# The first stage of an encoder layer: LayerNorm's scale and bias spread by TensorE, and the value projections moved beside the transposes

### What is the reference?

```python
def layer_norm(x, g, b):
    mu = jnp.mean(xf, axis=-1, keepdims=True)
    var = jnp.mean(jnp.square(xf - mu), axis=-1, keepdims=True)
    return (xf - mu) * lax.rsqrt(var + LN_EPS) * g + b
...
x = layer_norm(x, ln_emb_g, ln_emb_b)          # x: (8, 2048, 1024)
proj = x @ w_in[l]
na_q, na_k, na_v, hg_q, hg_i, hg_og, hg_ff, hg_fb, mem_q, gates = jnp.split(proj, ...)
y_na = neighbourhood_attention(na_q, na_k, na_v, na_rpb[l])    # 8 heads of 64
y_hg = hgrn2_bidirectional(...)                # gated linear recurrence, both directions
y_mem = memory_attention(mem_q, mem, w_mem_kv[l])
merged = sigmoid(g_na) * (y_na @ w_na) + sigmoid(g_hg) * (y_hg @ w_hg) + sigmoid(g_mem) * (y_mem @ w_mem)
x = layer_norm(ALPHA * x + merged @ w_out[l], ln1_g[l], ln1_b[l])
h = jnp.square(jax.nn.relu(x @ w_ff1[l]))
x = layer_norm(ALPHA * x + h @ w_ff2[l], ln2_g[l], ln2_b[l])
```

### What was edited?

The scale and the bias are loaded as two rows on one partition. TensorE multiplies each half row by a column of ones, which puts it on all partitions of a PSUM bank, and ScalarE copies the four banks to gbuf and bbuf. In the order of the groups, the value projection of tile 4(tb+1)+k stands right behind the transposes of that tile, among the query and key groups of block tb; eight groups instead of twelve are left for the stretch after the last of these. ScalarE evicts a transposed tile ahead of the next tile's square root, not behind it.

```diff
+        rowgb = A.at(RC + 20 * KB + 16 * KB + 8 * KB, [1, 2, D], F32)
+        rowone = A.at(RC + 20 * KB + 16 * KB + 4 * KB, [1, 128], F32)
...
         for i in range(4):
             start_order += [("t", i), ("p", 0, 8 + i)]
-        for r in range(8):
-            start_order.append(("p", 0, r))
-            if r % 2 == 1:
-                start_order.append(("t", 4 + r // 2))
-        for tb in range(1, 4):
-            for r in range(12):
+        for tb in range(4):
+            for r in range(8):
                 start_order.append(("p", tb, r))
-                if r % 3 == 2 and tb < 3:
-                    start_order.append(("t", 4 * tb + 4 + r // 3))
+                if r % 2 == 1 and tb < 3:
+                    start_order += [("t", 4 * tb + 4 + r // 2), ("p", tb + 1, 8 + r // 2)]
...
-        mix_order, start_order = start_order[-12:], start_order[:-12]
+        mix_order, start_order = start_order[-8:], start_order[:-8]
         mix_order = mix_order[:3] + [x for u, p in enumerate(mix_order[3:]) for x in (p, ("u", u))]
-        mix_order += [("u", u) for u in range(9, NU)]
+        mix_order += [("u", u) for u in range(5, NU)]
...
                 if i == 0:
+                    for r in range(2):
+                        sp.dma(rowgb[:, r, :], lnp_d[r:r + 1, :], d_row)
                     sp.dma(ident, ident_d, d_id)
-                    sp.dma(gbuf, lnp_d[0:1, :].to_broadcast([128, D]), d_gb)
-                    sp.dma(bbuf, lnp_d[1:2, :].to_broadcast([128, D]), d_gb)
...
+            pool.go(e.memset(rowone, 1.0), g_row)
...
+            pe.wait_ge(d_row, 32)
+            pe.wait_ge(g_row, 1)
+            for k in range(4):
+                pe.go(e.matmul(out=bank(k), lhsT=rowone, rhs=rowgb[:, k // 2, (k % 2) * 512:(k % 2) * 512 + 512], start=True,
+                               stop=True), p_gb)
...
+            for k in range(4):
+                act.wait_ge(p_gb, k + 1)
+                copy((gbuf, bbuf)[k // 2][:, (k % 2) * 512:(k % 2) * 512 + 512], bank(k), a_gb)
             ln0_sqrt(0)
             for x in start_order:
                 if x[0] == "t":
+                    x0_evict(x[1])
                     if x[1] + 1 < NT:
                         ln0_sqrt(x[1] + 1)
-                    x0_evict(x[1])
...
-                dve.wait_ge(d_gb, 32)
+                dve.wait_ge(a_gb, 2)
                 dve.go(e.scalar_tensor_tensor(out=x, in0=x, scalar=st[:, 0:1], in1=gbuf, op0=ALU.subtract, op1=ALU.mult),
                        v_g0)
...
+                dve.wait_ge(a_gb, 4)
```

More of the change, by code:

```diff
@@ L335, in build_program @@
         d_id, v_g0, v_x0 = sem("d_id"), sem("v_g0"), sem("v_x0")
+        d_row, g_row, p_gb, a_gb = sem("d_row"), sem("g_row"), sem("p_gb"), sem("a_gb")
         v_st0, v_ag0, a_sq0, v_rc0, v_nm0 = (sem(n) for n in ("v_st0", "v_ag0", "a_sq0", "v_rc0", "v_nm0"))
@@ L396, in na_bank @@
         def na_bank(g):
-            return g % 6 if g < 36 else 4 + g % 2
+            return g % 6 if g < 40 else 4 + g % 2
         def na_scores(u):
-            return pp[u % 2 if u < 12 else u % 3]
+            return pp[u % 2 if u < 8 else u % 3]
         na_heads = [(hb, h, j) for hb in range(4) for j in range(NT) for h in (2 * hb, 2 * hb + 1)]
@@ L708, in na_proj @@
                 pe.wait_ge(d_wna[r // 4], 16)
-                pe.wait_ge(a_nae, g - 5 if g < 38 else g - 1)
+                pe.wait_ge(a_gb, 4)
+                pe.wait_ge(a_nae, g - 5 if g < 42 else g - 1)
                 for kc in range(8):
@@ L733, in scores @@
                 bk = na_scores(u)
-                pe.wait_ge(a_nae, 48 if chunks[-1] >= 12 or u >= 12 else 12 * (chunks[-1] // 4 + 1))
-                pe.wait_ge(a_nae, 36)
-                pe.wait_ge(a_pT, u - 1 if u < 15 else u - 2)
+                pe.wait_ge(a_nae, 48 if u >= 8 else 1 + max(na_group(tb, r) for tb in range(chunks[-1] // 4 + 1) for r in range(12)))
+                pe.wait_ge(a_nae, 40)
+                pe.wait_ge(a_pT, u - 1 if u < 11 else u - 2)
                 pe.wait_ge(g_bias, 5 * (h + 1))
@@ L1255, in act_program @@
             mem_evict(7)
-            act.wait_ge(d_gb, 64)
+            act.wait_ge(d_gb, 32)
             for t in (gbuf, bbuf):
```

### Where does the old version spend its time?

The page is one execution under the profiler, slowest core; times in us unless marked ns, Lnnn a source line. Parts: engine busy times, 40 slices in busy tenths (PEclk is TensorE's granted clock), DMA queues, the critical chain, the costliest instruction groups (busy, mean ns, idle before and its releaser), DMA issues.

```text
span 1408.7 us, 19019 instructions; the slowest of 8 cores (1398.6 to 1408.7 us)
## 1 busy us (share of the span) xinstructions
PE 1264.3 (90%) x7608; PEld 609.9 (43%) x7608; DVE 784.5 (56%) x1275; ACT 531.4 (38%) x930; POOL 270.7 (19%) x244
## 2 busy tenths in 40 slices
PE   0898999988686869899999999798999999999996
PEld 0444555443333334454444444344444444444442
DVE  1861111157585865254544454898637466463798
ACT  0444777565656563472222222343130211203100
POOL 0007151014151424014444443000000000000000
PEclk9999999999898989999999999999999999999998
DMA  9521004011010143185333341803342322130122
GB/s 192 174 65 40 14 28 61 1 16 23 8 23 9 16 87 64 24 175 99 64 87 70 64 94 32 193 1 59 61 60 30 50 41 30 30 60 1 45 90 105
DMA packets 43080, 84.09 MB, mean 60 GB/s; under 512 B 2672, under 2 KB 25584, under 8 KB 41968
## 3 DMA queue, kind: packets, MB, share of 16 engines
q0 software_dynamic: 30480, 39.85, 19.4%
q1 hardware_dynamic: 12512, 43.03, 9.3%
HBM read 110.66 MB, written 12.06 MB: 87 GB/s over the span
## 4 chain that ended last, share of the span: by engine, by line
PE 67%; DVE 18%; ACT 6%; DMA 4%; issue 4%; POOL 1%; SPq 0%; DVEq 0%; POOLq 0%; ACTq 0%
PE pp L1036 15%; PE pp L997 12%; PE pp L1047 10%; PE pp L1002 6%; PE pp L820 4%; DVE big L1306 4%; PE pp L743 3%; ACT big L1057 3%; DVE big L1498 3%; PE pp L712 3%; PE pp L740 2%; PE pp L817 2%; PE pp L755 2%; DMA big<-x 2%; PE pp L716 2%
## 5 line engine op out<-in xcount | busy, mean ns | idle before, releaser
L1057 ACT ACTIVATE big<-pp 128x512 f32<-128x512 f32 (+4 forms) x610 | 387.6, 652 | 658.2 <-PE pp L1036 266.4
L1306 DVE TENSOR_TENSOR big<-pp,big 128x512 f32<-128x512 f32 (+2 forms) x496 | 321.0, 655 | 329.0 <-ACT big L1057 131.3
L1036 PE MATMUL pp<-big 128*128 128x512 bf16 x1024 | 225.4, 381 | 0.0
L1047 PE MATMUL pp<-big 128*128 128x512 bf16 x1024 | 222.3, 379 | 0.0
L997 PE MATMUL pp<-big 128*128 128x512 bf16 x768 | 181.4, 379 | 1.2 <-ACT big L1057 1.2
L1047 PEld LDWEIGHTS pp<-big 128*128 128x128 bf16 x1024 | 100.2, 98 | 120.9 <-issue 0.2
L1036 PEld LDWEIGHTS pp<-big 128*128 128x128 bf16 x1024 | 100.1, 98 | 119.0 <-issue 1.6
L820 PE MATMUL pp<-big 128*128 128x512 bf16 x512 | 128.6, 402 | 7.2 <-ACT big L1057 7.2
L997 PEld LDWEIGHTS pp<-big 128*128 128x128 bf16 x768 | 75.1, 98 | 91.8 <-issue 1.4
L1002 PE MATMUL pp<-big 128*128 128x512 bf16 x384 | 98.5, 379 | 0.0
L630 POOL TENSOR_TENSOR big<-big 128x512 bf16<-128x512 f32 (+1 forms) x64 | 79.0, 1255 | 58.1 <-DVE big L1401 58.0
(11 more groups left out here) (104 smaller groups left out, 1226.3 us busy)
## 6 DMA issues: line engine op xcount, KB each, us to landing
big<-x SPq DMA_DIRECT2D x32, 512.0 KB, 5.1
big<-w_ff POOLq DMA_DIRECT2D x16, 1024.0 KB, 9.4
y<-big SPq DMA_DIRECT2D x23, 512.0 KB, 2.7
big<-w_mg POOLq DMA_DIRECT2D x8, 768.0 KB, 9.3
big<-lnp SPq DMA_DIRECT2D x8, 512.0 KB, 13.2
big<-w_hgs POOLq DMA_DIRECT2D x16, 256.0 KB, 5.8
big<-nab SPq DMA_DIRECT2D x8, 448.0 KB, 3.9
big<-y SPq DMA_DIRECT2D x7, 512.0 KB, 16.9
```

Of the source, the lines that this page charges most:

```text
L1036: pe.go(e.matmul(out=bk, lhsT=w1[g % 2][:, kc, fb * 128:(fb + 1) * 128], rhs=x1T[:, kc, tb * 512:(tb + 1) * 512], start=(kc == 0), stop=(k ...
L1047: pe.go(e.matmul(out=bk, lhsT=hT[g_ % 3][:, fb, i * 128:(i + 1) * 128], rhs=w2[g_ % 3][:, fb, hf * 512:(hf + 1) * 512], start=(g_ == g and ...
L1057: act.go(e.activation(out=out, in_=in_, func=func, scale=scale), s)
L1306: dve.go(e.tensor_tensor(out=out, in0=in0, in1=in1, op=op), s)
```

### What were the times without the change?

| what | value |
|---|---|
| time, median of 3 runs | 1410.45 us (1409.7 to 1546.64) |
| the profiled execution: time, span | 1409.88 us, 1408.7 us |
| TensorE matmuls busy | 1264.3 us (90%) |
| VectorE, ScalarE, GpSimd busy | 56%, 38%, 19% |
| 10 to 20 us: TensorE and VectorE busy; DMA | 0.00 and 0.00 us; 188 GB/s, share 1.00 |
| 40 to 50 us: TensorE, VectorE busy | 6.16, 9.35 us |
| 140 to 200 us: TensorE, ScalarE busy | 59.89, 45.01 of 60 us |
| TensorE's projections of queries and keys (L712) waiting for ScalarE, to 130 us | 4.6 us |
| TensorE's attention units (L740) waiting for GpSimd's tables, to 130 us | 2.4 us |

### What was expected?

Until 115 us the kernel was taken as bound first by loads, then by TensorE. Losses of 13.5 + 8 + 15 + 0.5 = 37 us against 46.2 gave a gain of about 9 to 10 us: 1401 us, range 1393 to 1410.

### What happened to the run time?

Change in run time: -0.74%.

The changed kernel takes 1400.92 us (median; the kernel before beside it 1411.0 us). The ratio is 0.9926, with an interval from 0.9903 to 0.9948: about 10 us faster, within 2%. The profiled execution took 1400.38 us, its span is 1399.3 us (before 1409.88 and 1408.7). Some executions of either kernel show a lower granted clock on one die or both and take up to 11% longer (1546.64 and 1561.44 us here); the ratios are those of the others, and where a profiled execution was slowed on one die, its trace is read on a core of the other.

The account below looks back on a forecast made before the run.

Parts of the forecast that it names:

- The buffers at about 12 us, the first tile normalized at 14 us, the first transposes at 13.5 us: At the kernel's start, rows, four small matmuls and four 0.6 us evictions replace the broadcasts; 13.5 us lost in the sum.
- VectorE paces the first four tiles at 4.2 us each, 17 us with 8.7 us of work: Over the first four tiles TensorE waits on VectorE's pace: 17 us holding 8.7 us of TensorE work, 8 us lost.
- Twelve waits of about 1.2 us: From the fifth tile on, each value projection waits for its own tile's eviction on ScalarE: 12 times, 15 us.
- The wait for the attention's tables falls from 2.4 to about 0.5 us: Before the second attention unit, TensorE's wait for the bias tables shrinks from 2.4 us to about 0.5 us.
- The sum of 37 us lost, against 46.2 us: TensorE's losses up to the second attention unit: 13.5 + 8 + 15 + 0.5 = 37 us against 46.2 before.
- The later stages pass it on: After the first stage, the later stages, bound by TensorE, should pass on the gain of about 9 to 10 us.
- The least certain point, when tiles two to four land: Early loads: 3 MB of weights share 188 GB/s with the tiles; the sum stands if they come 5 us apart or less.
- The way to the other side: Weights take most of the load rate, fourth tile at 38 us, twelve waits nearer 2 us: 1414 us; no chance given.

### Why was the prediction right?

**The main cause.** The LayerNorm scale and bias, and the second tile of rows behind them in the same queue, arrive early. As two broadcast loads of 512 KB each they were on chip at 28.3 us; as two rows spread by TensorE they are ready at 13.1 us, and TensorE's first transposes start at 15.1 us, not 31.0 us. The second tile is there at 15.6 us, not 33.5 us, and the first value projection starts at 17.4 us, not 36.4 us. With this part alone the kernel took 1393.92 us, 16 us less than before (ratio 0.9884). The prediction named only the scale and bias as what TensorE waited for. This part also brought a late identity matrix, which held the weight loads back (the last point below). The new order of the groups, as written, is a loss: alone it took 1418.26 us, 8 us more than before (ratio 1.0055), since each value projection right behind its tile's transposes waits for ScalarE. With one other group put between the two the kernel took 1382.01 us, against 1400.92 us as changed. What was not tried is to keep the broadcasts and hold the weight loads back: the weights took 74% of the DMA engines' time from 15 to 28 us, while the broadcasts came in.

The prediction had 1401 us, a gain of 9 to 10 us; measured was 1400.92 us. Step by step:

- **The buffers at about 12 us, the first tile normalized at 14 us, the first transposes at 13.5 us.** This term was too small by 1.6 us. The four small matmuls took 7.16 us together, ScalarE's last copy ended at 13.06 us, the tile was ready at 14.83 us, and the transposes began at 15.12 us. What released them was not the tile but the identity matrix, which landed at 13.9 us and still had to be cast by GpSimd. The prediction also gave the sum 13.5 us where its own text had the tile at 14.
- **VectorE paces the first four tiles at 4.2 us each, 17 us with 8.7 us of work.** Measured: from the first transposes at 15.12 us to the end of the fourth value projection at 32.10 us, 17.0 us. The size came out by luck. VectorE had the first tile ready at 14.8 us and the fourth at 28.4 us, three paces and not four, 13.6 us with 0.8 us of waiting for a load; the other 3.6 us are the fourth tile's transposes, eviction and value projection, which the prediction did not name.
- **Twelve waits of about 1.2 us.** Measured: eleven of 1.25 us and one of 1.46 us, 15.2 us in all. They were real: with a group between the transposes and the value projection they vanished, and the second attention unit started 16.1 us earlier.
- **The wait for the attention's tables falls from 2.4 to about 0.5 us.** Measured: 0.66 us.
- **The sum of 37 us lost, against 46.2 us.** With the measured terms it is 15.1 + 8.3 + 15.2 + 0.7 = 39.3 us (8.3 is 17.0 less 8.7), which would make the gain 6.9 us. But the second unit came 2.0 us earlier with four groups (6.9 us) less behind it, 8.9 us. The rest was an omission on the other side: in the kernel before, the first eight value matmuls took 3.57 us and not 1.90, and the first two sets of transposes 1.03 and 0.90 us and not 0.61, some 2.4 us that the prediction counted as work. After the change the first eight value matmuls take 3.57 us as well, but they fall where TensorE waits for VectorE anyway: VectorE's second and third tile are 4.4 us apart instead of 4.2, so about 0.2 us of them shows. Two errors of about 2 us cancelled; the total was nearer than its terms.
- **The later stages pass it on.** They did. The first projection of the HGRN2 stage began, in each kernel on one core of its trace, at these times:

| kernel | first HGRN2 projection, us | time, us |
|---|---|---|
| before | 263.0 | 1411.0, 1410.08 |
| new order alone, broadcasts kept | 272.1 | 1418.26 |
| as changed, ScalarE's square root ahead of the eviction | 256.7 | 1404.36 |
| as changed | 252.0 | 1400.92 |
| rows through TensorE alone, old order | 245.2 | 1393.92 |
| as changed, value projection one group later | 235.9 | 1382.01 |

  The spread at 260 us is 36.2 us and at the end 36.25 us: what the first stage saves is found at the end, to within 2 us in each kernel.

- **The least certain point, when tiles two to four land.** They landed in time: VectorE waited 0.82 us for the second tile, and not for a load again until the fourth was done. The way to the other side that was named, a fourth tile at 38 us and waits near 2 us, did not come: its transposes began at 28.46 us. The prediction named the doubt but not what decided it, so this was luck. GpSimd issues the second and third weight block only behind the identity, which came late, so from 13 to 19 us the tiles had the DMA engines nearly alone (2.02 MB, almost four tiles). From 20 to 28 us, with the weights beside them, the tiles' queue moved 0.53 MB, one tile in 8 us. An estimate from that: with the identity on time, tiles two to four would have come about 8 us apart until the weights were in, not 4.2, and part of the gain would have gone. No run tried it.

### What carries over to other kernels?

A constant that every partition needs is loaded as one row and spread on chip, if the first stage waits for it; what such a change is worth is the wait of the engine that it holds up and of the loads queued behind it, not the bytes (1 MB of 84 here). When one engine writes what another turns around before the next step may read it, put a piece of independent work between: the same groups in another order were worth 18 us here. A change of two parts that gains should be timed part by part, since one may pay for the other.

### What did the runs show of the hardware that was not expected?

**Two queues on the DMA engines took turns, one packet each, and the packets of the weights took the longest.** The x tiles, the scale and bias and the identity are in SyncE's queue (q1), the weights in GpSimd's (q0). The kernel before moved only 188 GB/s between 10 and 20 us although its DMA engines were always busy. The DMA view after, first from 6 to 10 us (the first weight block and the identity), then from 15 to 18 us, when the second weight block is not yet moving, then from 20 to 28 us, with weights and tiles together (queue, kind: packets, MB, share of 16 engines):

```profile
DMA packets 132, 0.61 MB, mean 151 GB/s; under 512 B 0, under 2 KB 62, under 8 KB 62
q0 software_dynamic: 70, 0.57, 96.8%
q1 hardware_dynamic: 62, 0.03, 6.6%
...
DMA packets 270, 0.98 MB, mean 326 GB/s; under 512 B 31, under 2 KB 31, under 8 KB 270
q1 hardware_dynamic: 270, 0.98, 101.1%
...
DMA packets 285, 1.54 MB, mean 193 GB/s; under 512 B 32, under 2 KB 32, under 8 KB 161
q0 software_dynamic: 139, 1.02, 70.7%
q1 hardware_dynamic: 146, 0.53, 28.4%
```

The same view of the kernel before, from 15 to 28 us, while VectorE waits for the broadcasts:

```profile
DMA packets 403, 2.26 MB, mean 174 GB/s; under 512 B 36, under 2 KB 36, under 8 KB 219
q0 software_dynamic: 200, 1.51, 74.1%
q1 hardware_dynamic: 203, 0.75, 25.1%
```

The tiles alone run at 326 GB/s. The weights, with 97% of the engines' time, run at 151. While both queues have work their packet counts are nearly equal: 139 and 146, 200 and 203. The Trainium skill, in "DMA: Bandwidth & Descriptors", section "Queues, rings and completion order", says that an engine takes turns between the queues it has work for, a packet at a time. These counts agree. So SyncE's queue got one packet of 3.7 KB for each weight packet of 7.5 KB and moved 0.75 MB in 13 us. An estimate from these rows: alone, at 326 GB/s, the 1 MB of the broadcasts would take some 3 us. The broadcasts were late because of the weights beside them more than by their own bytes. Why a weight packet takes so long is not shown.

**The identity came later although less was loaded.** Its 64 KB landed 11.7 us after their issue, against 3.6 us before. It was issued at 2.15 us, behind the two rows of 4 KB, instead of 1.48 us. The weights' first packets move from about 4 us on. Before, the identity was mostly ahead of them: 105 of its 128 packets of 0.5 KB had moved by 4.5 us, the rest by 5 us. After, its packets moved only from 6 us on, and met them: from 6 to 10 us, in the first three lines above, SyncE's queue moved 62 packets with only 0.03 MB, about one small packet for each weight packet. Why they did not start before 6 us is not shown. Taking turns by packet is hard on a load of small packets. The late identity held up the first transposes by about 0.3 us, but also the issue of the second and third weight block, from 5.4 to 14.9 us, since GpSimd casts the identity first. That is what gave the x tiles some six undisturbed microseconds.

**The small matmuls of one row are not small.** Four of 1 x 128 by 1 x 512 in f32, which the trace lists as eight, took 7.16 us, 1.79 us each, though they multiply a single row; a bf16 one of 128 x 128 by 128 x 512 takes 0.216 us in the steady rhythm (1.73 us for eight). The first eight value matmuls are slow too: 3.57 us, 0.446 us each, against 1.90 us later. The Trainium skill says in "FP8 and Floating Point Precision", section "TensorE Precision Notes", that true FP32 takes four passes through the array. Four times 0.446 us is 1.78 us, which agrees with the 1.79 us if these four matmuls ran at the slow pace. The slow matmuls are the first of each kernel, while TensorE still stands idle between its groups: one value projection of 3.57 us in the kernel before, three of 3.57 to 3.60 us with the new order and the broadcasts, on a core whose TensorE idled 28.0 us and then 3.2 us again. The granted clock of the profile is 1.00 in these stretches and in the later ones alike, so it does not show the difference, and the cause stays open.
